# Shared expert tiles moved to fifth and sixth place, and ten modulation pieces moved from the end of layer 0's experts into DeltaNet heads 0 to 4

## The chip, the cores and the metric

The kernel runs on one core of a Trainium2 chip. The metric is the device time of one execution in microseconds (us); before the change it is 1547.13 us, the median of three runs (1544.36 to 1551.98). All data is float32.

## What is computed

The reference is one inference step of a two-layer model on 128 context tokens and 512 latent tokens of 1024 features (five tiles of 128 tokens):

```python
for layer in range(2):
    mod = split(silu(cond) @ w_mod[layer] + b_mod[layer], 6)     # one row for c_ctx, one for c
    h = rms_norm(x, g1) * (1 + mod[1]) + mod[0]
    m = attention_and_conv(h) if layer == 0 else bidirectional_gated_deltanet(h)   # 8 heads each
    x = x + mod[2] * m
    h = rms_norm(x, g2) * (1 + mod[4]) + mod[3]
    x = x + mod[5] * hier_moe(h)                                  # 16 experts, 2 per token
```

Two parts of it matter here. `hier_moe` sends each token to two of 16 experts (1024 to 256 features by a gate and an up matrix, back by a down matrix). `silu(cond) @ w_mod[1]` is the modulation of layer 1: a product of two rows (the two conditionings) with a matrix of 1024 x 6144. Columns 0 to 2047 of it (`mod[0]`, `mod[1]`) are needed as layer 1 begins, the rest only when the DeltaNet is done.

## The kernel before

The program is written by hand: five instruction streams (TensorE `pe`, VectorE `dve`, ScalarE `act`, GpSimd `pool`, SyncE `sp`), each a chain of stage functions, and semaphores between them. Each stream runs in order, so a wait holds up everything behind it on its engine. `sp` issues most of the loads; `pool` issues the indirect gathers and scatters.

**Experts** (`moe_sp`, `moe_pool`, `moe_pe`, `moe_act`, `moe_dve`, once per layer). The experts are ranked by load. The tokens of ranks 0 to 11 have a tile of up to 128 tokens each; ranks 12 and 13 share one tile, 64 tokens each, and 14 and 15 another: 14 tiles, followed by a loop for surplus tokens that runs at least once. For a tile, `pool` gathers the tokens from `h2d` (L1720), `pe` transposes them (L1786), multiplies by gate and up (L1794, shared tile L1814) and by down (L1805, shared tile L1834), `dve` weights the result into `yb` (L1881, function `y_out`) and `pool` adds it to `ysum` in memory by a scatter (L1724). A shared tile is scattered in two halves. Each scatter waits until the one before it has landed, since two may add to one row; there are three `yb` buffers, so `y_out` of tile t waits for the scatter of tile t - 3. Weights of 3 MB per expert go to four slots; the load for place i waits until the tile that used the slot, `tile_of[i - 4]`, is through (L1651, L1652, L1655). `tile_list` sets the order of the tiles in both layers; before, the shared ones stand seventh and eleventh. In the loop at the end `pool` gathers and scatters once more and then waits for that scatter (L1717); then all engines meet, and `comb_sp` (L1957) reads `ysum` back.

**Modulation pieces.** `w_mod` is loaded in pieces of 512 columns by half of the rows (1 MB) and multiplied by `block_rows` (L343): 16 matmuls for a piece, each a weight load of 2 columns and 128 moving columns; the trace shows a float32 matmul as two records. Thirty pieces run in earlier gaps. The last ten, columns 3584 to 6143 of layer 1, are loaded by `late_load` (L329) behind the last expert weights on `sp`, into slots that the experts have left, and multiplied by `late_steps` behind the surplus tile on `pe`. ScalarE copies them out first thing in `comb0_act`; `heads_pool` begins with `finish_rows` (bias, scale, four stores; L400, L404, L406) and `load_gate_rows`.

**DeltaNet heads** (`heads_pe`, `heads_act`, `heads_dve`, `heads_pool`, `heads_sp`, eight heads in a row). A head begins with `levels`: a triangular inverse by four levels of 32 x 32 blocks (L2345), where `pe` and `dve` take turns (L2759, L2766). `fill(n)` puts chunks of the next head's projection (L2283) between the two halves of a level. Then five steps of the recurrence follow (L2415 to L2434). `sp` loads, per head, two states, the next but one head's weights (`head_weights`, L2064, three loads of 512 KB, when the head before has been projected), and stores two states (L2093); `decay_rows` (L2069) sits ahead.

Of the kernel before, what the change touches and what calls it, by code (L numbers as in the profile page):

```python
# [22 lines left out]
P = 128  # L23
# [30 lines left out]
NFULL = 12  # L54
# [63 lines left out]
def build_program(nc, I, O):  # L118
    with ExitStack() as ctx:
        def sb(name, shape, dt=F32):  # L120
# [14 lines left out]
                 "hd_kT": ("mod_vecT", 4), "hd_tkn": ("mod_col_mm", 4), "hd_kk": ("mod_step_mm", 40),  # L135
                 "hd_cp": ("mod_vec_ev", 4), "hd_silu": ("cond_ready", 1), "hd_rk": ("in_hT_act", 10), "hd_knT": ("mod_raw", 6),
# [4 lines left out]
                 "hd_rows": ("in0_w_lat", 16), "hd_states": ("in0_w_glu", 32), "mod_late_w0": ("mod_step_w0", 240), "mod_late_w1": ("mod_step_w1", 240)}  # L141
# [72 lines left out]
        phase_no = {}  # L214
# [38 lines left out]
        def load_act(act):  # L253
# [38 lines left out]
        def step_psum(i):  # L292
# [7 lines left out]
            return bank(7, P, n % 3 * P) if n < 3 else bank(7, P, (n - 3) * P) if n < 7 else bank(0, P)  # L300
# [22 lines left out]
        def late_load(sp, i):  # L323
            l, b, half = step_block(i)
            j = i - MSTEP_LATE
            what, n = LATE_FREE[j]
            sp.wait_ge(S({"gu": "moe0_gu_mm", "x": "moe0_xT", "dn": "moe0_dn_mm"}[what]), n)
            w = I["w_mod"][l].rearrange("(k p) n -> p k n", p=P)
            sp.dma_start(step_slot(i).rearrange("p (k n) -> p k n", k=4),  # L329
                         w[:, 4 * half:4 * half + 4, b * 512:(b + 1) * 512]).then_inc(S(f"mod_late_w{j // LATE_FIRST}"), 16)  # L330

        def late_steps(pe, part):
            count_wait(pe, f"mod_late_w{part}", 16 * LATE_FIRST)
            for i in range(MSTEP_LATE + LATE_FIRST * part, MSTEP_LATE + LATE_FIRST * (part + 1)):
# [2679 lines left out]
```

## Time and profile before

| What | Value |
|---|---|
| Runs | 1547.13 us median (1544.36, 1547.13, 1551.98) |
| Profiled execution | 1549.61 us; its span from first to last instruction 1547.5 us |
| TensorE busy | 1397.3 us (90%), mean granted clock 0.971 |
| VectorE, ScalarE, GpSimd busy | 814.2 us (53%), 470.1 us (30%), 205.1 us (13%) |
| DMA | 265.45 MB, mean 172 GB/s |
| Experts of layer 0 and 1 | first scatter at 437.6 and 1361.5 us, end at 623.5 and 1535.9 us |
| Heads | from 678 to 1198 us, 60 to 64 us each |

A timeline row reads: start and length in us, engine, line, operation, output <- inputs, shape, count of records merged, and in brackets the idle time ahead of it with what ended it ("issue" is idle time that nothing in the profile explains). A wait row reads: who waited for whom, us in total, times, longest.

### The profile page before, as it was taken

How to read it: one execution, taken by the hardware profiler on the slowest of the kernel's cores; microseconds unless marked ns; L12 is line 12 of the kernel's file. 1: busy time of each engine (PE TensorE's matmuls, PEld its weight loads, DVE VectorE, ACT ScalarE, POOL GpSimd, SP SyncE). 2: the span in 40 equal slices, each digit the busy share in tenths (PEclk: the TensorE clock that was granted, in tenths of full speed). 3: DMA queues.
4: the chain of work that ended last, by engine and by line, in shares of the span. 5: the costliest groups of instructions: out<-in, count | busy, mean ns of one | idle time of the engine just before them, and what ended most of it. 6: DMA issues, size and time to landing. Idle time of an engine off the chain costs nothing.

```text
span 1547.5 us, 33618 instructions
## 1 busy us (share of the span) xinstructions
PE 1397.3 (90%) x14422; PEld 964.2 (62%) x14422; DVE 814.2 (53%) x1604; ACT 470.1 (30%) x1057; POOL 205.1 (13%) x199
## 2 busy tenths in 40 slices
PE   4999989999899997779998898998988999899993
PEld 3555557745487776456776776776755445587772
DVE  2377678736633432535666565665653726544331
ACT  3101755512100000544555544554522202100000
POOL 2200020101321212131011010110100001312221
PEclk9999999999999998889999999999999999999997
DMA  9954673222799999521101201111010432899985
GB/s 344 339 168 136 201 236 121 72 109 109 253 369 360 386 368 299 158 90 41 46 22 49 64 23 47 52 37 60 6 61 4 163 127 104 294 367 374 380 288 132
DMA packets 103412, 265.45 MB, mean 172 GB/s; under 512 B 7648, under 2 KB 37608, under 8 KB 93888
## 3 DMA queue, kind: packets, MB, share of 16 engines
q1 hardware_dynamic: 88096, 206.22, 36.7%
q0 software_dynamic: 15168, 57.08, 12.9%
q8 instruction: 114, 1.87, 0.5%
q14 instruction: 34, 0.28, 0.1%
HBM read 235.29 MB, written 35.32 MB: 175 GB/s over the span
## 4 chain that ended last, share of the span: by engine, by line
PE 61%; DMA 13%; DVE 11%; issue 7%; ACT 4%; DVEq 2%; POOL 1%; POOLq 0%; ACTq 0%; SPq 0%
DMA ysum<-arena,small 11%; PE psum L983 8%; PE psum L2283 8%; PE psum L1794 5%; PE psum L635 5%; PE psum L2345 4%; PE psum L1805 3%; PE psum L2295 2%; PE psum L2842 2%; PE psum L343 2%; PE psum L533 2%; PE psum L999 2%; PE psum L1010 1%; PE psum L1022 1%; DVE modN L2655 1%
## 5 line engine op out<-in xcount | busy, mean ns | idle before, releaser
L2283 PE MATMUL psum<-hT,ring 128*128 128x384 f32 (+1 forms) x736 | 242.9, 455 | 0.7 <-ACTq L218 0.7
L2283 PEld LDWEIGHTS psum<-hT,ring 128*128 128x128 f32 x736 | 129.1, 195 | 35.4 <-issue 3.9
L1794 PEld LDWEIGHTS psum<-arena,ring 128*128 128x128 f32 x1024 | 119.0, 196 | 12.3 <-issue 10.3
L1794 PE MATMUL psum<-arena,ring 128*128 128x128 f32 x1024 | 120.5, 280 | 4.1 <-DVE arena L1873 4.1
L1915 DVE TENSOR_TENSOR arena<-arena,psum 128x256 f32<-128x256 f32 x30 | 12.6, 421 | 191.0 <-PE psum L1794 166.5
L792 DVE SCALAR_TENSOR_TENSOR arena<-arena,params_sb 128x655 f32<-128x655 f32 x120 | 106.1, 906 | 6.3 <-issue 0.9
L2345 PEld LDWEIGHTS psum<-arena 32*32 32x32 f32 x5120 | 54.7, 109 | 65.7 <-issue 38.0
L1724 POOL DMA_INDIRECT ysum<-arena,small x34 | 57.6, 1693 | 263.4 <-DMA ysum<-arena,small 138.2
L2345 PE MATMUL psum<-arena 32*32 32x32 f32 x5120 | 63.6, 198 | 30.4 <-issue 18.7
L983 PE MATMUL psum<-ring,arena 128*128 128x512 f32 x160 | 72.6, 608 | 1.0 <-ACTq L218 1.0
L635 PE MATMUL psum<-hT,ring 128*128 128x512 f32 (+1 forms) x256 | 72.1, 438 | 0.7 <-ACT modN L463 0.7
L1894 ACT ACTIVATE arena<-psum 128x256 f32<-128x256 f32 x30 | 11.5, 384 | 200.6 <-PE psum L1794 173.0
L983 PE MATMUL psum<-ring,hT 128*128 128x512 f32 x160 | 70.7, 596 | 1.2 <-ACTq L218 1.2
L1873 ACT COPY arena<-psum 128x512 f32<-128x512 f32 x30 | 17.6, 586 | 167.0 <-PE psum L1786 167.0
L2822 POOL TENSOR_TENSOR arena<-arena,consts_sb 128x640 f32<-128x640 f32 x8 | 10.5, 1317 | 383.7 <-PE psum L2395 383.4
L1805 PE MATMUL psum<-ring,arena 128*128 128x512 f32 x128 | 57.8, 594 | 1.3 <-DVE arena L1915 1.3
L635 PEld LDWEIGHTS psum<-hT,ring 128*128 128x128 f32 x256 | 38.3, 191 | 30.8 <-issue 30.8
L983 PEld LDWEIGHTS psum<-ring,arena 128*128 128x128 f32 x160 | 30.1, 194 | 36.5 <-issue 34.7
L983 PEld LDWEIGHTS psum<-ring,hT 128*128 128x128 f32 x160 | 29.7, 190 | 36.1 <-issue 34.6
L1305 DVE TENSOR_TENSOR arena<-psum,modG 128x512 f32<-128x512 f32 x20 | 13.8, 689 | 69.7 <-PE psum L983 69.7
L1881 DVE SCALAR_TENSOR_TENSOR arena<-psum,small,junk 128x512 f32<-128x512 f32 x60 | 42.8, 748 | 11.0 <-PE psum L1805 7.0
L1794 PEld LDWEIGHTS psum<-arena 128*128 128x128 f32 x384 | 43.8, 192 | 2.9 <-issue 2.9
(517 smaller groups left out, 2753.5 us busy)
## 6 DMA issues: line engine op xcount, KB each, us to landing
arena<-in_w_mod SPq DMA_DIRECT2D x18, 1024.0 KB, 5.3
ring<-in_m_w_gate SPq DMA_DIRECT2D x18, 1024.0 KB, 7.3
ring<-in_m_w_up SPq DMA_DIRECT2D x18, 1024.0 KB, 9.5
ring<-in_m_w_down SPq DMA_DIRECT2D x18, 1024.0 KB, 10.9
ring<-in_w_mod SPq DMA_DIRECT2D x17, 1024.0 KB, 5.5
modN<-in_m_w_down SPq DMA_DIRECT2D x16, 1024.0 KB, 13.4
ring<-in_c_w_in SPq DMA_DIRECT2D x24, 512.0 KB, 6.4
arena<-in_m_w_gate SPq DMA_DIRECT2D x8, 1024.0 KB, 8.4
```

What stands on the lines that cost most here:

```text
L343: m = pe.matmul(out[32 * j:32 * j + 2, :], cond[:, k, :], w[:, c0:c0 + P], start=(k == 0), stop=(k == KC - 1))
L533: m = pe.matmul(bank(t, LAT), hT[:, k, tok(t)], ring[:, 0, k * LAT:(k + 1) * LAT], start=(k == 0), stop=(k == KC - 1))
L635: m = pe.matmul(out, ring[:, s, c0:c0 + P], hT[:, k, o:o + n], start=(k == 0), stop=(k == KC - 1))
L792: m = dve.scalar_tensor_tensor(out=acc[:, fc, :], in0=src, scalar=conv_w(fc, k), in1=acc[:, fc, :], op0=ALU.mult, op1=ALU.add)
L983: m = pe.matmul(out_bank(l, n), lhs[:, k, tok(t)], ring[:, OUT_SLOT[l][nb], k * 512:(k + 1) * 512], start=(k == 0), stop=(k == KC - 1))
L999: m = pe.matmul(bank(b, n0), qT[0:QK, h, tok(qt)], kT[0:QK, h, k0 * P:k0 * P + n0], start=True, stop=True)
L1724: pool.indirect_dma_start(out=ysum[l], out_offset=bass.IndirectOffsetOnAxis(ap=idx, axis=0), in_=yb[q][part, :], in_offset=None, compute_o ...
L1794: m = pe.matmul(bank((2, 4)[half] + (1, 3)[half] * q, P, f * P), gu_slot[s][:, c0:c0 + P], xgT[:, q, k, :], start=(k == 0), stop=(k == KC ...
L1805: m = pe.matmul(bank(5 + nb), hidT[:, q, k, :], dn_slot[s][:, k * D + nb * 512:k * D + nb * 512 + 512], start=(k == 0), stop=(k == 1))
L1881: dve.scalar_tensor_tensor(out=yb[q][:, c], in0=bank(5 + half), scalar=w, in1=gate_row[:, c], op0=ALU.mult, op1=ALU.mult).then_inc(S(f"moe ...
L2283: m = pe.matmul(bank(un % 2, w), ring[:, s, c0k:c0k + P], hT[:, k, o:o + w], start=(k == 0), stop=(k == KC - 1))
L2345: m = pe.matmul(bank(b, 32, 32 * i)[QD(q), :], lhs(5 * g + i, q), rhs(5 * g + i, q), start=True, stop=True)
```

## The change

`tile_list` puts the shared tiles (`NFULL`, `NFULL + 1`) fifth and sixth, in both layers. The ten late pieces leave the end of layer 0's experts. They become five blocks of eight rows of `w_mod` (2 MB in five loads, semaphore `late_w`), one for each of heads 0 to 4: 12, 12 and 8 matmuls at three places in levels 3 and 4 of the head, summed in a free quarter of PSUM bank 3, and copied out by ScalarE behind `inverse_blocks`. The block of head 0 is loaded ahead of the heads; that of head h + 1 once head h's is multiplied (`late_mm`, which uses the semaphore of `ln_tok` again). `finish_rows` and `load_gate_rows` go from the start of `heads_pool` to its end. The two copies at the head of `comb0_act` go.

```diff
-        tile_list = [0, 1, 2, 3, 4, 5, NFULL, 6, 7, 8, NFULL + 1, 9, 10, 11]
+        tile_list = [0, 1, 2, 3, NFULL, NFULL + 1, 4, 5, 6, 7, 8, 9, 10, 11]
...
+        LATE_HEADS = (MSTEP - MSTEP_LATE) // 2
+        late_slot = [ring[:, 0, 3072:4096], ring[:, 1, 3072:4096], at(15360, 1024), ring[:, 2, 640:1152], ring[:, 2, 3200:3712]]
+        LATE_K = [(0, 3), (3, 6), (6, 8)]
...
+        def late_load(sp, h):
+            if h >= 1:
+                count_wait(sp, "late_mm", h)
+            l, b, _ = step_block(MSTEP_LATE + 2 * h)
             w = I["w_mod"][l].rearrange("(k p) n -> p k n", p=P)
+            k = 0
+            for slot in late_slot:
+                n = slot.shape[1] // 512
+                sp.dma_start(slot.rearrange("p (k n) -> p k n", k=n), w[:, k:k + n, b * 512:(b + 1) * 512]).then_inc(S("late_w"), 16)
+                k += n
+
+        def late_rows(pe, h, part):
+            if part == 0:
+                count_wait(pe, "late_w", 16 * len(late_slot) * (h + 1))
+                if h >= 1:
+                    count_wait(pe, "late_raw", h)
+            for k in range(*LATE_K[part]):
+                m = block_rows(pe, late_row(k), bank(3, P, 2 * P), k, k + 1)
+            if part == len(LATE_K) - 1:
+                m.then_inc(S("late_mm"), 1)
...
-            if l == 0:
-                for i in range(MSTEP_LATE, MSTEP):
-                    late_load(sp, i)
...
-            if l == 0:
-                late_steps(pe, 0)
-                arrive(pe, "pe")
-                late_steps(pe, 1)
-                for other in ("act", "dve", "pool"):
-                    pe.wait_ge(S(f"{other}_phase_done"), phase_no["moe0"])
-            else:
-                barrier(pe, "pe", "moe1")
+            barrier(pe, "pe", f"moe{l}")
...
             decay_rows(0)
+            late_load(sp, 0)
             for h in range(H):
...
+                if h + 1 < LATE_HEADS:
+                    late_load(sp, h + 1)
                 for c, name in ((2, "new_sf"), (3, "new_sb")):
...
                         fill(2 if lev == 1 else 1)
+                        if lev >= 3 and h < LATE_HEADS:
+                            late_rows(pe, h, 2 * (lev - 3))
...
                         fill(2)
+                        if lev == 3 and h < LATE_HEADS:
+                            late_rows(pe, h, 1)
...
                 inverse_blocks(h)
+                if h < LATE_HEADS:
+                    count_wait(act, "late_mm", h + 1)
+                    act.copy(raw_row[:, (3 + h) * P:(4 + h) * P], bank(3, P, 2 * P)).then_inc(S("late_raw"), 1)
                 if more:
                     take_unit(n, 1)
```

TensorE, levels 3 and 4 of head 0, before (L2345 the blocks, L2283 the projection of the next head; order rows count a float32 matmul once):

```order
L2345 MATMUL psum<-arena 32x32 x40
L2283 MATMUL psum<-hT,ring 128x384
L2345 MATMUL psum<-arena 32x32 x40
L2283 MATMUL psum<-hT,ring 128x384 x2
L2345 MATMUL psum<-arena 32x32 x40
L2283 MATMUL psum<-hT,ring 128x256
L2345 MATMUL psum<-arena 32x32 x40
L2283 MATMUL psum<-hT,ring 128x256 x2
```

and now (L2338 the blocks, L2276 the projection, L347 the modulation):

```order
L2338 MATMUL psum<-arena 32x32 x40
L2276 MATMUL psum<-hT,ring 128x384
L347 MATMUL psum<-ring,small 2x128 x12
L2338 MATMUL psum<-arena 32x32 x40
L2276 MATMUL psum<-hT,ring 128x384 x2
L347 MATMUL psum<-ring,small 2x128 x4
L347 MATMUL psum<-arena,small 2x128 x8
L2338 MATMUL psum<-arena 32x32 x40
L2276 MATMUL psum<-hT,ring 128x256
L347 MATMUL psum<-ring,small 2x128 x8
L2338 MATMUL psum<-arena 32x32 x40
L2276 MATMUL psum<-hT,ring 128x256 x2
```

Thirty-two matmuls came in behind the fills, three times ahead of a half of a level.

SyncE's queue in the loop over heads, before:

```order
L2084 DMA ring<-in_state_fwd 128x128 [waits hd_sv]
L2084 DMA ring<-in_state_bwd 128x128
L2064 DMA ring<-in_c_w_in 128x8x128 [waits hd_pj]
L2064 DMA ring<-in_c_w_in 128x8x128 x2
L2093 DMA out_new_sf<-ring 128x128 [waits hd_fin]
L2093 DMA out_new_sb<-ring 128x128 [waits hd_fin]
L2069 DMA hbuf<-gcd 128x1280 [waits hd_d]
```

and now (`ln_tok` is `late_mm`):

```order
L2076 DMA ring<-in_state_fwd 128x128 [waits hd_sv]
L2076 DMA ring<-in_state_bwd 128x128
L2055 DMA ring<-in_c_w_in 128x8x128 [waits hd_pj]
L2055 DMA ring<-in_c_w_in 128x8x128 x2
L329 DMA ring<-in_w_mod 128x2x512 [waits ln_tok]
L329 DMA ring<-in_w_mod 128x2x512
L329 DMA arena<-in_w_mod 128x2x512
L329 DMA ring<-in_w_mod 128x512 x2
L2087 DMA out_new_sf<-ring 128x128 [waits hd_fin]
L2087 DMA out_new_sb<-ring 128x128 [waits hd_fin]
L2060 DMA hbuf<-gcd 128x1280 [waits hd_d]
```

The five loads stand between the weights and the stores, and wait for the products of the same head's levels.

## Rows read from the trace of the kernel before

**Rows 1.** The page, part 4: the chain that ended last, shares by line.
```profile
DMA ysum<-arena,small 11%; PE psum L983 8%; PE psum L2283 8%; PE psum L1794 5%; PE psum L635 5%; PE psum L2345 4%; PE psum L1805 3%; PE psum L2295 2%; PE psum L2842 2%; PE psum L343 2%; PE psum L533 2%; PE psum L999 2%; PE psum L1010 1%; PE psum L1022 1%; DVE modN L2655 1%
```

**Rows 2.** Timeline of POOL, experts of layer 0: scatters and the last wait.
```profile
483.45 1.59 POOL L1724 DMA_INDIRECT ysum<-arena,small  x1 [8.58 <-DVE arena L1881]
...
506.91 1.46 POOL L1724 DMA_INDIRECT ysum<-arena,small  x1 [9.13 <-DVE arena L1881]
516.23 2.22 POOL L1724 DMA_INDIRECT ysum<-arena,small  x1 [7.87 <-DMA ysum<-arena,small]
...
527.87 2.01 POOL L1724 DMA_INDIRECT ysum<-arena,small  x1 [8.12 <-DMA ysum<-arena,small]
...
613.73 1.61 POOL L1724 DMA_INDIRECT ysum<-arena,small  x1 [0.16 <-issue]
...
623.32 0.19 POOL L1717 TENSOR_TENSOR small<-consts_sb 128x1 f32<-128x1 f32 x1 [6.04 <-DMA ysum<-arena,small]
```

**Rows 3.** Timeline of POOL, experts of layer 1: the same places.
```profile
1430.84 1.46 POOL L1724 DMA_INDIRECT ysum<-arena,small  x1 [9.13 <-DVE arena L1881]
...
1527.26 1.59 POOL L1724 DMA_INDIRECT ysum<-arena,small  x1 [0.16 <-issue]
...
1535.66 0.19 POOL L1717 TENSOR_TENSOR small<-consts_sb 128x1 f32<-128x1 f32 x1 [5.06 <-DMA ysum<-arena,small]
```

**Rows 4.** Timeline of PE, end of layer 0's experts: surplus tile, then late pieces.
```profile
593.36 1.96 PE L1786 MATMUL psum<-consts_sb,arena 128*128 128x128 f32 x8 [6.20 <-DMA arena<-h2d,small]
596.61 10.18 PE L1794 MATMUL psum<-arena,ring 128*128 128x128 f32 x64 [1.29 <-DVE arena L1873]
...
611.01 1.93 PE L343 MATMUL psum<-ring,small 128*2 128x128 f32 x64
```

**Rows 5.** Timeline of PE, end of layer 1's experts: surplus tile.
```profile
1511.38 1.09 PE L1786 MATMUL psum<-consts_sb,arena 128*128 128x128 f32 x8 [0.28 <-DMA arena<-h2d,small]
1513.76 7.41 PE L1794 MATMUL psum<-arena,ring 128*128 128x128 f32 x64 [1.29 <-DVE arena L1873]
```

**Rows 6.** Timeline of DVE, layer 1: last half of the surplus tile's result.
```profile
1525.58 0.75 DVE L1881 SCALAR_TENSOR_TENSOR arena<-psum,small,junk 128x512 f32<-128x512 f32 x1 [0.97 <-PE psum L1805]
```

**Rows 7.** Windows: us, busy time of each engine, PEclk, DMA share, GB/s.
```profile
590.00:600.00 10.00, 5.35 (x24) 4.96 (x25) 3.00 (x6) 0.59 (x1) 1.58 (x1) 0.61 1.06 352
```

**Rows 8.** DMA issues from 558 to 595 us: count, KB each, median us to landing.
```profile
ring<-in_w_mod SPq DMA_DIRECT2D x3, 1024.0 KB, 18.8
```

**Rows 9.** DMA issues from 513 to 518 us, weights behind a shared tile.
```profile
ring<-in_m_w_gate SPq DMA_DIRECT2D x1, 1024.0 KB, 14.1
```

**Rows 10.** Timeline of PE, level 3 of head 1.
```profile
769.28 0.91 PE L2283 MATMUL psum<-hT,ring 128*128 128x384 f32 x2
770.13 1.03 PE L2345 MATMUL psum<-arena 32*32 32x32 f32 x80
771.09 1.56 PE L2283 MATMUL psum<-hT,ring 128*128 128x384 f32 x4
```

**Rows 11.** Timeline of DVE, the same level.
```profile
769.04 0.68 DVE L2759 TENSOR_TENSOR arena<-psum,consts_sb 128x160 f32<-128x160 f32 x2 [2.05 <-PE psum L2345]
```

**Rows 12.** Timeline of PE in layer 0: one piece between other matmuls.
```profile
84.44 1.05 PE L343 MATMUL psum<-arena,small 128*2 128x128 f32 x32
85.42 7.13 PE L635 MATMUL psum<-hT,ring 128*128 128x512 f32 x16
```

**Rows 13.** Waits of PE from 755 to 1036 us, heads 1 to 5.
```profile
PE psum L2345 <- issue: 8.8, 8, 2.7
```

**Rows 14.** Timeline of SP: weights of head 3, as head 1 begins.
```profile
755.53 2.31 SPq L2064 DMA_DIRECT2D ring<-in_c_w_in  x3
```

**Rows 15.** Timeline of ACT, head 1: the copy behind `inverse_blocks`.
```profile
784.49 0.37 ACT L2515 COPY modN<-psum 128x256 f32<-128x256 f32 x1 [0.20 <-PE psum L2283]
```

**Rows 16.** Timeline of DVE, head 0: two taps beside `finish_rows`, and two later.
```profile
663.23 2.95 DVE L2658 SCALAR_TENSOR_TENSOR modN<-modN,params_sb 128x641 f32<-128x641 f32 x2
...
690.63 1.85 DVE L2658 SCALAR_TENSOR_TENSOR modN<-modN,params_sb 128x641 f32<-128x641 f32 x2
```

More of the change, by code:

```diff
@@ L134, in build_program @@
                  "cb_y0": ("mod_w0", 16), "cb_y1": ("mod_w1", 16), "cb_y2": ("mod_w2", 16), "cb_y3": ("mod_w3", 16), "cb_y4": ("mod_vec", 64),
-                 "hd_kT": ("mod_vecT", 4), "hd_tkn": ("mod_col_mm", 4), "hd_kk": ("mod_step_mm", 40),
-                 "hd_cp": ("mod_vec_ev", 4), "hd_silu": ("cond_ready", 1), "hd_rk": ("in_hT_act", 10), "hd_knT": ("mod_raw", 6),
+                 "hd_kT": ("mod_vecT", 4), "hd_tkn": ("mod_col_mm", 4), "hd_kk": ("mod_step_mm", 30),
+                 "hd_cp": ("mod_vec_ev", 4), "hd_silu": ("cond_ready", 1), "hd_rk": ("in_hT_act", 10), "hd_knT": ("mod_raw", 4),
                  "hd_conv": ("mod_col", 3), "hd_kn": ("in_hT_dve", 10),
@@ L299, in step_psum @@
                 return bank(7, P, n * P) if n < 4 else bank(3, P, (n - 4) % 4 * P)
-            return bank(7, P, n % 3 * P) if n < 3 else bank(7, P, (n - 3) * P) if n < 7 else bank(0, P)
+            return bank(7, P, n % 3 * P)
         def mod_sp(sp):
@@ L321, in step_load @@
                          w[:, 4 * half:4 * half + 4, b * 512:(b + 1) * 512]).then_inc(S(f"mod_step_w{i % 2}"), 16)
[L323 to L327, printed above, removed]
-            w = I["w_mod"][l].rearrange("(k p) n -> p k n", p=P)
[L329 to L334, printed above, removed]
-                l, b, half = step_block(i)
-                block_rows(pe, step_slot(i), step_psum(i), 4 * half, 4 * half + 4).then_inc(S("mod_step_mm"), 1)
+        def late_load(sp, h):
+            if h >= 1:
+                count_wait(sp, "late_mm", h)
+            l, b, _ = step_block(MSTEP_LATE + 2 * h)
+            w = I["w_mod"][l].rearrange("(k p) n -> p k n", p=P)
+            k = 0
[12 more added lines that the diff above has]
+                m.then_inc(S("late_mm"), 1)
         def block_rows(pe, w, out, k0, k1):
@@ L1964, in comb0_act @@
             act.activation(view(small, 1099, 1), C("eps"), ACT.Sqrt)
-            raw_out(act, MSTEP, raw_row[:, 3 * P:7 * P], bank(7))
-            act.copy(raw_row[:, 7 * P:8 * P], bank(0, P)).then_inc(S("mod_raw"), 1)
             def square(t):
@@ L2116, in gates_pe @@
             unread_products(pe, 3)
-            pe.wait_ge(S("mod_raw"), 6)
             for t in range(NT):
@@ L2812, in heads_pool @@
             pool.drain()
-            pool.wait_ge(S("mod_bias"), 320)
-            finish_rows(pool, 1, 3, 8)
-            pool.wait_ge(S("mod_stored"), 192)
-            load_gate_rows(pool, 1, 2, "mod_bc")
             for h in range(H):
@@ L2825, in heads_pool @@
                 pool.tensor_tensor(NTm, A, rep(betam[:, h, :], P, 2), ALU.mult).then_inc(S("hd_masked"), 1)
+            pool.wait_ge(S("mod_bias"), 320)
+            count_wait(pool, "late_raw", LATE_HEADS)
+            finish_rows(pool, 1, 3, 8)
+            pool.wait_ge(S("mod_stored"), 192)
+            load_gate_rows(pool, 1, 2, "mod_bc")
             barrier(pool, "pool", "heads1")
```

9 lines of the change are left out of this document (2 added, 7 removed).

## The prediction

> **What bounds the kernel now.** I read the chain of waits on the page first, then its order in time, then the timelines of single engines in the two expert stages and in the heads. TensorE holds most of the chain, but the largest single entry is not a matmul: the scatters into `ysum` take 11% [rows 1]. The timeline of GpSimd shows where. Up to the scatter at 483.45 us each scatter waits for VectorE (L1881), so the stage runs at TensorE's pace. From the first shared tile, at 506.91, each waits for the landing of the one before it: 516.23, 527.87 and so on, 9.3 and 11.6 us apart [rows 2].
>
> The same program text runs twice, so the end of layer 1's experts shows what the end of layer 0's costs without the late pieces. From the first scatter of the seventh tile to the last wait of the stage it is 623.32 - 506.91 = 116.4 us in layer 0 [rows 2] and 1535.66 - 1430.84 = 104.8 us in layer 1 [rows 3]. The difference of 11.6 us has its place in the rows of TensorE: in layer 0 the surplus tile waits 6.20 us for its gather, and its gate and up products then take 10.18 us [rows 4], against 0.28 and 7.41 us in layer 1 [rows 5]. In that stretch the DMA engines are full (share 1.06) and the granted clock is 0.61, a mixture of the two levels of 2.4 and 1.2 GHz, behind the wait [rows 7]; the loads of `w_mod` that fill them need 18.8 us to land [rows 8]. The late products themselves lie beside the last scatter [rows 4] and cost the chain nothing.
>
> In the heads it is the other way round. In level 3 of head 1 TensorE's fill begins at 769.28, its blocks at 770.13, the next fill at 771.09, each as the last one ends [rows 10], while VectorE has waited 2.05 us for TensorE [rows 11]. There TensorE is the path.
>
> **The change part by part.** The sum is made against the profiled execution, 1549.61 us, which stands 2.48 us above the median of the runs.
>
> Late pieces out of layer 0's experts: without ten loads of 1 MB the end should look like that of layer 1, -11.6 us. What would be late next is the scatter of the surplus tile, as in layer 1. Behind the stage nothing follows that the late products held up: the copies in `comb0_act` go with them.
>
> Shared tiles fifth and sixth: their scatters are two each, so the chain of scatters is busy from the fifth tile, at 483.45, instead of the seventh. The third scatter from there comes at best after 9.3 + 11.6 = 20.9 us, against 506.91 - 483.45 = 23.5 us before [rows 2]; ten scatters follow from it in either order, the third included. So the chain gains up to 2.6 us. It is not worth that much: the surplus tile's result is complete at 1525.58 + 0.75 = 1526.33, its scatter goes at 1527.26 [rows 3, 6], and TensorE before it waited 0.28 us [rows 5]. TensorE's pace stays, so at most 0.9 + 0.3 = 1.2 us is to be had in each layer; I take half, -0.6 us, twice. Against it stands the weight queue. Behind a shared tile a gate matrix lands 14.1 us after its issue [rows 9]; two such tiles in a row add their delays, and I bound the landing by twice that, 28 us. It is due three tiles later, 3 x 11.5 us by the pace of the scatters, so TensorE should not wait. Were each of ten scatters 0.3 us slower for it, the layer would lose 3 us; that is my other end. Together -1.2 us, between -2.4 and +6.
>
> Late products in the heads: 32 matmuls per head. Where a piece of 16 stands between other matmuls today, it begins at 84.44 and the next work begins at 85.42, so it takes 0.98 us [rows 12]. Ten pieces are 9.8 us, all on the path, since the three places in levels 3 and 4 lie where TensorE never waits [rows 10, 11]. The lower end is a piece that hides in part: TensorE waited 8.8 us on "issue" in heads 1 to 5 [rows 13], and slower products could let such stalls shrink by perhaps a third, 3 us. The upper end is 11 us, for three seams instead of two per head. I take +9.8 us.
>
> Their loads: the first block goes ahead of the heads, where SyncE's queue has time. The other four go out in heads 0 to 3 as level 4 begins, ahead of two small stores that are due later, so nobody waits for the queue. The product comes a head later, some 50 us, against 18.8 us for the slowest landing seen [rows 8]. But such bursts have a price: three loads of 1.5 MB in all go at 755.53 as a head begins [rows 14], and in five heads TensorE stood for 8.8 us in all, 2.7 at most, with nothing that the profile can name [rows 13], some 6 us after each burst. I read these as instructions that come late because the loads are in their way. Four new bursts cost between nothing and 4 x 2.7 = 10.8 us. I take 0.5 us each, +2.0, nearer the low end, because behind level 4 only a fraction of the dense 32 x 32 blocks is left to fetch.
>
> On this point the Trainium skill speaks, in "Runtime: NRT & Kernel Launch", section Instruction fetch mechanics: the sequencer prefetches by its own DMA queue in blocks of 16 KiB, and this is hidden, since instructions are dispatched slower than they arrive. By that page this term would be nothing and the sum 2 us lower; the stalls of rows 13 speak against it for this kernel.
>
> ScalarE's copy of 128 x 128 goes where the engine had 0.20 us to spare [rows 15]; with some 0.27 us by my estimate from the 0.37 us of that twice as wide copy, five of them cost 0.07 us each, +0.3 us. `finish_rows` leaves the start of head 0, where two taps of VectorE took 2.95 us instead of 1.85 [rows 16], and goes behind GpSimd's last mask in head 6, where VectorE runs taps again: -1.1 and +1.1, together 0. GpSimd is then free for the whole of head 7, so its stores and the gate rows are done before the stage ends.
>
> The sum: -11.6 - 1.2 + 9.8 + 2.0 + 0.3 = -0.7 us. That is 1548.9 for the profiled execution and **1546.4 us** against the median. What the end of layer 0's experts gives, the heads take back. About 0.5%, 7.7 us, is what a measurement of this kernel can tell from no change.
>
> **The rivals.**
> - *Slower, by late instructions.* Each of the four new bursts stalls TensorE as long as the longest stall seen, 2.7 us [rows 13], and the clock falls behind it as it did behind the wait in rows 7. Price: 10.8 instead of 2.0 us, and 0.5 us of slow clock each, +10.8: 1557 us. It is slower than the bound from about 2.6 us per burst. For it: every burst of a head's weights has such a stall near. Against: fewer dense instructions follow.
> - *Faster, because the products hide.* If levels 3 and 4 have slack that the rows don't show, or the products replace stalls, most of the 9.8 us is free: 1546.4 - 9.8 = 1537 us. It is faster than the bound if over 70% hides. Against it: VectorE waits for TensorE there, not the reverse [rows 11].
> - *Instructions come in time.* The new bursts stand where enough instructions are already in, no stall appears, and the time is 1546.4 - 2.0 = 1544.4 us, still no change. The page of the Trainium skill named above would have it so. Against it: the stalls of rows 13 behind the bursts that exist.
> - *The experts don't get shorter.* Two shared tiles in a row fill the DMA engines so that the scatter chain stays the bound to the end in both layers: -11.6 + 6 instead of -12.8, 1553.6 us. For it: the engines are already full beside the scatters, and bytes don't get fewer. Against it: the chain starts earlier by as much.
>
> **How the numbers follow.** My forecast, no change at 1546.4, has 0.48; instructions in time 0.14; experts not shorter 0.13, of which a fifth lies above the bound; slower by late instructions 0.10; hidden products 0.15. That makes faster 0.15, slower 0.10 + 0.03 = 0.13, same 0.72. The range is 1539 to 1555 us: it takes in the first three cases with the bounds of their terms, and leaves out most of the two outer ones, 0.2 in all.
>
> **What would show it.** In the new profile the last wait of layer 0's experts should stand some 128 us behind the scatter of the fifth tile's first half, as in layer 1; the surplus tile's gate and up at about 7.4 us, no wait for its gather over 1 us. Each of heads 0 to 4 should be about 2 us longer than before in levels 3 and 4, heads 5 to 7 as long as before. "Issue" rows of TensorE behind level 4 of heads 0 to 3 would carry the burst's price. I am wrong in the pieces if heads 0 to 4 grow by less than 1 us or more than 4 us, and wrong in the experts if a matmul there waits for a weight load or layer 1's stage changes by over 3 us.

## The result: slower by 0.6%, and where the time went

| Kernel | Median of 20 runs | Range |
|---|---|---|
| before | 1548.67 us | 1539.05 to 1560.43 |
| changed | 1559.07 us | 1550.51 to 1562.91 |

The ratio is 1.0061, with a 95% interval of 1.0043 to 1.0078: about 9.5 us slower. The forecast was no change, 1546.4 us, in a range of 1539 to 1555 us; it was wrong. The profiled execution has a span of 1558.8 us, 11.3 us more than that of before. It is one execution: its mean granted clock is 0.958, that of the 20 runs 0.965 on average (0.956 to 0.972, the longer runs mostly at the lower clock). The trace of before has 0.971, 39 further runs of it 0.968. So the two traces show more loss of clock than an average pair of runs does.

First the experts. In the timeline of GpSimd of the changed kernel, the scatters of layer 0 from the fifth tile's first half to the stage's last wait, and of layer 1 the first scatter and the last wait:

```profile
483.33 1.45 POOL L1725 DMA_INDIRECT ysum<-arena,small  x1 [9.12 <-DVE arena L1875]
492.27 1.61 POOL L1725 DMA_INDIRECT ysum<-arena,small  x1 [7.49 <-DMA ysum<-arena,small]
...
601.93 1.60 POOL L1725 DMA_INDIRECT ysum<-arena,small  x1 [0.45 <-issue]
...
608.94 0.19 POOL L1718 TENSOR_TENSOR small<-consts_sb 128x1 f32<-128x1 f32 x1 [3.88 <-DMA ysum<-arena,small]
...
1374.79 1.61 POOL L1725 DMA_INDIRECT ysum<-arena,small  x1 [9.98 <-DVE arena L1875]
...
1547.36 0.19 POOL L1718 TENSOR_TENSOR small<-consts_sb 128x1 f32<-128x1 f32 x1 [4.72 <-DMA ysum<-arena,small]
```

The chain of scatters now begins at 483.33, and the stage ends 125.6 us later (128 was expected). From the first scatter (at 437.60 us before and 436.94 now) to the last wait [rows 2] layer 0's stage shrinks from 185.7 to 172.0 us, layer 1's (from 1361.54 before) [rows 3] from 174.1 to 172.6. In the timeline of TensorE the surplus tile's gate and up products of both layers answer to [rows 4, 5]:

```profile
588.66 7.41 PE L1795 MATMUL psum<-arena,ring 128*128 128x128 f32 x64 [1.64 <-DVE arena L1867]
...
1526.16 7.41 PE L1795 MATMUL psum<-arena,ring 128*128 128x128 f32 x64 [1.29 <-DVE arena L1867]
```

Layer 0 now has the 7.41 us of layer 1, and the wait of 6.20 us for the gather is gone. On the page's chain the scatters fell from 11% [rows 1] to 7%:

```profile
PE psum L2276 9%; PE psum L987 8%; PE psum L1795 7%; DMA ysum<-arena,small 7%; PE psum L639 5%; PE psum L2338 4%; PE psum L1806 4%; PE psum L347 3%; PE psum L2288 3%; PE psum L2843 2%; PE psum L537 2%; PE psum L1003 2%; PE psum L1815 1%; PE
```

So the experts gave what they should, and the heads took far more. The windows of heads 0 to 4 (us, busy time of each engine, then granted clock, DMA share, GB/s), from the first 32 x 32 block of a head to that of the next, first of the kernel before:

```profile
693.92:756.70 62.78, 58.38 (x1010) 44.26 (x1010) 38.92 (x96) 31.01 (x78) 4.92 (x3) 0.95 0.14 40
756.70:817.11 60.41, 55.46 (x1009) 42.96 (x1009) 38.50 (x95) 31.70 (x79) 4.92 (x3) 1.00 0.16 44
817.11:877.07 59.96, 55.43 (x1010) 42.88 (x1010) 38.65 (x95) 31.64 (x79) 4.92 (x3) 1.00 0.16 44
877.07:939.17 62.10, 56.58 (x1009) 44.02 (x1009) 38.50 (x95) 32.04 (x79) 4.91 (x3) 0.97 0.16 43
939.17:1002.40 63.23, 56.67 (x1010) 44.15 (x1010) 38.63 (x95) 31.72 (x79) 4.92 (x3) 0.97 0.15 42
```

and of the changed kernel:

```profile
677.36:740.53 63.17, 58.80 (x1073) 44.78 (x1073) 38.95 (x96) 31.04 (x79) 4.91 (x3) 0.97 0.24 74
740.53:807.36 66.83, 61.46 (x1074) 47.07 (x1074) 37.21 (x95) 31.94 (x80) 4.92 (x3) 0.92 0.24 71
807.36:878.45 71.09, 64.29 (x1074) 49.52 (x1074) 36.19 (x95) 31.95 (x80) 4.92 (x3) 0.88 0.23 67
878.45:945.56 67.11, 61.32 (x1073) 47.43 (x1073) 37.82 (x95) 32.20 (x80) 4.92 (x3) 0.92 0.24 71
945.56:1009.56 64.00, 58.86 (x1073) 44.80 (x1074) 38.57 (x95) 31.74 (x80) 4.92 (x3) 0.97 0.15 41
```

Heads 0 and 4 grew by 0.4 and 0.8 us, heads 1, 2 and 3 by 6.4, 11.1 and 5.0: 23.7 us in all, where 12.1 were forecast. All five have the same 32 products. What sets the three apart is the granted clock: 1.00, 1.00 and 0.97 before, 0.92, 0.88 and 0.92 now. With two levels, head 2 at a mean of 0.88 spent 2 x 0.12 x 71.09 = 17 us at 1.2 GHz. I call such time "half clock" below, and add it up from windows of 2 us.

The timeline of TensorE in head 2 of the changed kernel shows the place:

```profile
813.81 0.21 PE L2338 MATMUL psum<-arena 32*32 32x32 f32 x1 [3.23 <-issue]
...
828.87 0.62 PE L347 MATMUL psum<-ring,small 128*2 128x128 f32 x16
829.42 1.16 PE L2338 MATMUL psum<-arena 32*32 32x32 f32 x80
...
835.41 0.47 PE L2383 MATMUL psum<-arena 32*32 32x32 f32 x10 [2.07 <-issue]
...
838.79 2.03 PE L2392 MATMUL psum<-ring,arena 64*64 64x64 f32 x20
...
845.72 1.06 PE L2418 MATMUL psum<-arena 128*128 128x128 f32 x4
```

beside the same work in head 2 of the kernel before:

```profile
840.38 1.20 PE L2395 MATMUL psum<-ring,arena 64*64 64x64 f32 x20
...
844.89 0.71 PE L2421 MATMUL psum<-arena 128*128 128x128 f32 x4 [0.50 <-DVE arena L2785]
```

and the loads on SyncE's queue in the changed kernel:

```profile
806.20 2.58 SPq L2055 DMA_DIRECT2D ring<-in_c_w_in  x3
829.55 0.88 SPq L329 DMA_DIRECT2D ring<-in_w_mod  x2
```

Two bursts go out in one head. The weights at 806.20 are followed by a stall of 3.23 us that ends 7.6 us later, the late block at 829.55 by one of 2.07 us that ends 5.9 us later. Behind the second the work of L2392 takes 2.03 us instead of 1.20: half clock. There the head loses its time: 13.7 of its 17 us of half clock follow the second stall. In head 1 6.8 of 10.2 us follow the late stall; in head 3 all 10.2 us follow the stall of 2.60 us at its start.

The rest of the 11.3 us: 2.2 us less between the experts and head 0, 2.8 more in heads 5 and 6, 3.3 more from head 7 to layer 1's experts, 1.0 less at the two ends.

### The profile page after: what moved, and what is told of

It is laid out like the page before. It is cut to its first block, busy times and chain, and to the rows that moved or that the text cites. A ratio compares the mean times of both kernels' runs of the same rounds, so it can differ in the third digit from the quotient of the medians.

```text
span 1558.8 us, 33639 instructions
## 1 busy us (share of the span) xinstructions
PE 1410.6 (90%) x14422; PEld 973.4 (62%) x14422; DVE 809.5 (52%) x1604; ACT 470.2 (30%) x1060; POOL 202.7 (13%) x199
## 3 DMA queue, kind: packets, MB, share of 16 engines
q0 software_dynamic: 15168, 57.08, 12.9%
q8 instruction: 114, 1.87, 0.5%
## 4 chain that ended last, share of the span: by engine, by line
PE 67%; DVE 10%; DMA 9%; issue 6%; ACT 5%; DVEq 2%; POOL 0%; POOLq 0%; ACTq 0%; SPq 0%
PE psum L2276 9%; PE psum L987 8%; PE psum L1795 7%; DMA ysum<-arena,small 7%; PE psum L639 5%; PE psum L2338 4%; PE psum L1806 4%; PE psum L347 3%; PE psum L2288 3%; PE psum L2843 2%; PE psum L537 2%; PE psum L1003 2%; PE psum L1815 1%; PE psum L1014 1%; PE psum L1026 1%
## 5 line engine op out<-in xcount | busy, mean ns | idle before, releaser
L2276 PE MATMUL psum<-hT,ring 128*128 128x384 f32 (+1 forms) x736 | 248.7, 463 | 1.4 <-issue 0.7
L2276 PEld LDWEIGHTS psum<-hT,ring 128*128 128x128 f32 x736 | 131.5, 199 | 36.7 <-issue 4.8
L1795 PEld LDWEIGHTS psum<-arena,ring 128*128 128x128 f32 x896 | 101.8, 192 | 10.9 <-issue 8.8
L1795 PE MATMUL psum<-arena,ring 128*128 128x128 f32 x896 | 102.9, 276 | 4.5 <-DVE arena L1867 4.5
L2338 PEld LDWEIGHTS psum<-arena 32*32 32x32 f32 x5120 | 55.7, 111 | 65.2 <-issue 41.7
L2338 PE MATMUL psum<-arena 32*32 32x32 f32 x5120 | 64.5, 200 | 33.0 <-issue 21.4
L987 PE MATMUL psum<-ring,arena 128*128 128x512 f32 x160 | 70.9, 596 | 1.0 <-ACTq L218 1.0
L1467 PE MATMUL psum<-consts_sb 128*128 128x512 f32 x90 | 46.4, 671 | 9.1 <-POOLq L218 9.1
L1806 PE MATMUL psum<-ring,arena 128*128 128x512 f32 x112 | 50.6, 594 | 1.3 <-DVE arena L1909 1.3
```

Source lines behind the costliest of these rows:

```text
L987: m = pe.matmul(out_bank(l, n), lhs[:, k, tok(t)], ring[:, OUT_SLOT[l][nb], k * 512:(k + 1) * 512], start=(k == 0), stop=(k == KC - 1))
L1467: pe.matmul(bank(4), ident, consts[:, 0:512], start=True, stop=True)
L1795: m = pe.matmul(bank((2, 4)[half] + (1, 3)[half] * q, P, f * P), gu_slot[s][:, c0:c0 + P], xgT[:, q, k, :], start=(k == 0), stop=(k == KC ...
L1806: m = pe.matmul(bank(5 + nb), hidT[:, q, k, :], dn_slot[s][:, k * D + nb * 512:k * D + nb * 512 + 512], start=(k == 0), stop=(k == 1))
L2276: m = pe.matmul(bank(un % 2, w), ring[:, s, c0k:c0k + P], hT[:, k, o:o + w], start=(k == 0), stop=(k == KC - 1))
L2338: m = pe.matmul(bank(b, 32, 32 * i)[QD(q), :], lhs(5 * g + i, q), rhs(5 * g + i, q), start=True, stop=True)
```

## The experiments

Two theories stood first. **Late instructions**: the loads make TensorE wait for its instructions, and the stall takes the clock down. **Products**: the narrow matmuls of L347 themselves are dear and pull the clock down. One table compares heads 0 to 4 of all runs, by one traced execution each (the five heads and their sum in us, issue waits of TensorE in them, half clock):

| Kernel | Late loads | Head's weights | Heads 0 to 4 | Sum | Issue | Half clock |
|---|---|---|---|---|---|---|
| before | none | at its start | 62.8 60.4 60.0 62.1 63.2 | 308.5 | 12.9 | 13.6 |
| changed | level 4 | at its start | 63.2 66.8 71.1 67.1 64.0 | 332.2 | 17.2 | 44.3 |
| e2 | left out | at its start | 63.1 64.3 64.3 65.4 62.6 | 319.7 | 12.9 | 17.0 |
| e3, 8 of 32 products | level 4 | at its start | 67.3 68.2 62.1 63.1 64.9 | 325.5 | 17.4 | 44.3 |
| e4 | mid head | at its start | 65.5 63.5 64.6 62.6 62.6 | 318.8 | 14.7 | 10.2 |
| e12 | level 4 in head 2 only | at its start | 64.6 62.0 71.2 66.8 62.9 | 327.4 | 14.6 | 34.0 |
| e7 | mid head | mid head | 62.0 60.3 60.8 61.2 61.1 | 305.4 | 3.7 | 3.4 |
| e7 again | mid head | mid head | 62.4 61.0 60.7 61.8 62.6 | 308.6 | 6.0 | 6.8 |
| e9 | level 4 | mid head | 60.7 61.9 63.1 61.2 59.9 | 306.7 | 8.1 | 0.0 |
| e10 | level 4, 512 KB | mid head | 63.0 61.3 60.6 60.9 60.6 | 306.4 | 5.5 | 3.4 |
| e11 | level 4 | mid head, but head 2 | 61.5 61.6 64.5 65.6 60.2 | 313.4 | 9.5 | 13.6 |
| e5 | mid head | mid head, but z of head 7 | 62.8 60.7 60.0 60.7 60.8 | 304.9 | 3.9 | 3.4 |
| e1, tile order alone | none | at its start | 62.7 60.8 59.8 61.9 62.8 | 308.0 | 12.5 | 17.1 |
| e6, no late pieces | none | mid head | 60.6 58.0 57.8 59.4 59.0 | 294.7 | 4.3 | 3.4 |
| e8, no late pieces | none | mid head | 59.2 57.7 57.2 59.6 59.5 | 293.2 | 4.3 | 0.0 |
| e8 again | none | mid head | 60.3 58.2 57.8 58.8 58.9 | 294.0 | 3.5 | 3.4 |

**e2: no late loads for heads 1 to 4.**

```diff
-                count_wait(pe, "late_w", 16 * len(late_slot) * (h + 1))
+                count_wait(pe, "late_w", 16 * len(late_slot))
...
-                if h + 1 < LATE_HEADS:
-                    late_load(sp, h + 1)
```

> Leaves out the loads of the late blocks for heads 1 to 4; their products run on the rows of block 0. Theory late instructions (the 2 MB that go out behind level 4 of heads 0 to 3 make TensorE wait for its instructions some 6 us later, and the stall lets the clock fall for 7 to 14 us): the stalls of 1.56, 2.07 and 0.31 + 0.74 us behind level 4 of heads 1 to 3 go, these heads take 62 to 64 us instead of 66.8, 71.1 and 67.1, and the time is about 1541 us. Theory products (the 32 narrow matmuls of a head are themselves dear and pull the clock down): heads 1 to 3 stay within 1 us of 66.8, 71.1 and 67.1, and the time is about 1558 us.

The modulation that comes out differs, so layer 1's experts get other tokens (198.5 us instead of 172.6), and the time as a whole, 1570.94 us, says nothing; the heads stand ahead of that. The stalls of 1.56 and 2.07 us and those of head 3 are gone, heads 1 to 3 take 64.3, 64.3 and 65.4 us. That speaks for late instructions, though the heads missed 62 to 64: the stalls at the head's start stayed (3.06 us in head 2, where the changed kernel has 3.23 and the kernel before 1.47).

**e3: 8 of the 32 products.**

```diff
-        LATE_K = [(0, 3), (3, 6), (6, 8)]
+        LATE_K = [(), (), (0, 7)]
-            for k in range(*LATE_K[part]):
+            for k in LATE_K[part]:
```

> Keeps all loads and leaves out 24 of the 32 late matmuls of each of heads 0 to 4. Theory late instructions: the stalls behind level 4 of heads 1 to 3 stay, and only about 1.5 us per head goes, so about 1551 us. Theory products: heads 1 to 3 fall back to within 1.5 us of the kernel before (60.4, 60.0, 62.1 us), about 1537 us.

Again only the heads count (layer 1's experts 199.3 us). The sum is 325.5: 6.7 us went with three quarters of the products, and the half clock is the same 44.3 us. The products are not what lowers it; e2, with all 32 of them, has 17.0 us. But the stalls did not stay where I expected them: 2.15 and 2.52 us behind level 4 of heads 0 and 1, none in heads 2 and 3. With fewer instructions ahead of them the bursts hit other heads.

**e4 and e5: the loads in mid head.** First the late blocks, then the weights as well, go behind the state stores and the next decay rows.

```diff
                 if h + 1 < H:
                     decay_rows(h + 1)
+                if 1 <= h < LATE_HEADS:
+                    late_load(sp, h)
+                if h >= 1:
+                    next_weights(h - 1)
...
-                if h + 1 < LATE_HEADS:
-                    late_load(sp, h + 1)
```

`next_weights(h)` holds the lines that issued the weights of head h + 2, or a half of z, at the start of head h; its two lines here are in e5 alone, where head 7's load of z stays at its start:

```diff
-                if h + 2 < H:
-                    head_weights(h + 2)
-                else:
...
+                if h + 1 == H:
+                    next_weights(h)
```

> Moves the loads of the late blocks from the end of level 4 to behind the state stores and the decay rows, some 15 us later, where TensorE runs large products. Theory late instructions, in the form that loads hurt only beside dense 32 x 32 blocks: as without the loads, heads 1 to 3 at 62 to 64 us, about 1541 us. In the form that loads hurt wherever they stand: a stall of 1 to 2 us turns up some 6 us behind the new place, about 1555 us. Theory products: about 1558 us.

> As the run with the late blocks in mid head, and the 1.5 MB of a head's weights (and the first 2 MB of the z matrix) go from the start of a head to the same place in mid head. Theory late instructions: the stalls at the head starts (1.4 to 3.2 us) go too, issue time in the heads falls from some 21 us to under 8 and the half clock stretches from 64 us to under 20, about 1526 us. If the stalls at the head starts come from the dense blocks alone, whatever the loads: about 1541 us. Theory products: about 1558 us.

e4: 1545.77 us, ratio 1.0012 (0.998 to 1.0043); e5: 1527.01 us, ratio 0.9872 (0.9822 to 0.9923). e4 gives back what the change lost, though it stands 5 us above its forecast; e5 came within 1 us of its own. The dense blocks alone stall little: with no load beside them the issue time of heads 0 to 4 is 3.9 us in e5, the longest wait 1.2 us.

**e1: the tile order alone, in the kernel before.**

```diff
-        tile_list = [0, 1, 2, 3, 4, 5, NFULL, 6, 7, 8, NFULL + 1, 9, 10, 11]
+        tile_list = [0, 1, 2, 3, NFULL, NFULL + 1, 4, 5, 6, 7, 8, 9, 10, 11]
```

> The kernel before with the shared tiles fifth and sixth and nothing else. By the sum: each expert stage 0.6 to 2 us shorter, about 1544.5 us. Rival, experts don't get shorter (the weight loads collide with the earlier scatters): 1550 us or more.

1543.16 us, ratio 0.9975 (0.9946 to 1.0005). The stages took 185.5 and 173.1 us, 0.2 and 1.0 less than before, in the one traced execution (1556.15 us, the longest of its ten). "Experts don't get shorter" falls, and the gain is no larger than the sum had it.

**e6, e7, e8: which loads, with and without the late pieces.** e6 is the kernel before with e5's two edits on `next_weights`. e7 is e5 with head 7's load of z behind its state stores too:

```diff
-                if h + 1 == H:
-                    next_weights(h)
...
+            next_weights(H - 1)
             count_wait(sp, "hd_states", 32 * H)
```

e8 is e6 with this edit and that of e1.

> The kernel before, in which only the weights of a head (and the first 2 MB of the z matrix) go from the start of a head to mid head. Theory late instructions: the issue time of TensorE in heads 0 to 5 falls from 13.7 us to under 5, seven heads take about 415 to 420 us instead of 433.9, about 1530 us. Rival, the stalls come from the dense blocks alone and mattered only beside the late products: within 4 us of 1547.

> The run with all loads in mid head, and the second 2 MB of the z matrix too go from the start of head 7 to behind its state stores. Theory late instructions: the stall of 2.89 us at the start of head 7 and the half clock behind it go, about 1523.5 us. Rival, dense blocks alone: 1527 us.

> The kernel before with the new tile order and all of a head's loads in mid head, the ten late pieces still at the end of layer 0's experts. By the sum's terms (end of layer 0's experts 11.6 us longer, heads 0 to 4 together 9.8 us shorter): within 3 us of the run with everything in mid head, 1522 to 1528 us. Rival, products that hide where no instruction is late: heads 0 to 4 as long as there, about 1536 us.

e6: 1528.45 us, 0.9902 (0.9869 to 0.9934). e7: 1527.30 us, 0.9896 (0.986 to 0.9932), no better than e5 by its interval. e8: 1520.23 us, 0.9852 (0.9797 to 0.9907), the shortest. So the weights at the head's start already cost the kernel before some 15 us. And with few stalls the windows of heads 0 to 4 (3.7 and 4.3 us of issue), here of e7 and of e8, give the price of the products:

```profile
678.14:983.56 305.42, 288.31 (x5365) 221.45 (x5365) 193.07 (x472) 158.66 (x395) 24.58 (x15) 0.99 0.24 71
```

```profile
689.85:983.05 293.20, 275.98 (x5046) 214.09 (x5046) 193.09 (x472) 157.91 (x390) 24.59 (x15) 1.00 0.17 45
```

305.42 - 293.20 = 12.2 us, all of it busy time of TensorE (12.3). They do not hide.

Both ran again on one chip:

> The run with everything in mid head, again, beside the next on one chip. By the traces of both the late products cost heads 0 to 4 12.2 us and the end of layer 0's experts gains 10.9 us, so it should stand within 3 us of the next; if the products were a loss, 5 us or more behind it.

> The kernel before with new tile order and all loads of a head in mid head, again: 1520 to 1527 us, and within 3 us of the run before it if the change's second part is worth nothing either way.

e7: 1524.34 us, 0.9861 (0.9834 to 0.9887); e8: 1521.20 us, 0.9842 (0.9811 to 0.9872). They are 3.1 us apart, just over the 3 us set for it, and the first runs of the two were 7.1 us apart, e8 the shorter both times. The intervals overlap in both pairs, so a loss isn't shown, but moving the pieces into the heads is no gain even where few instructions are late: the heads pay 12.2 and 14.6 us for the 11 that the experts gain. (The 14.6 holds 2.5 us more of issue waits in e7 again than in e8 again.)

**e9: the late loads alone back behind level 4**, in e7.

```diff
-                if 1 <= h < LATE_HEADS:
-                    late_load(sp, h)
...
+                if h + 1 < LATE_HEADS:
+                    late_load(sp, h + 1)
```

> The run with everything in mid head, in which only the loads of the late blocks go back behind level 4, where the change has them. Theory late instructions, each burst by itself: stalls of 0.7 to 2.5 us turn up some 6 us behind level 4 in two or three of heads 0 to 3, with half clock behind them, and heads 0 to 4 grow together by 10 to 15 us, about 1540 us. Rival, a burst hurts only where another has emptied the store of instructions earlier in the same head: heads within 3 us in all, about 1528 us, as my sum's term of 2.0 us had it.

This missed, and taught most. The median is 1528.13 us, 0.991 (0.9878 to 0.9942): the rival's number. Yet the stalls came, in length as in the changed kernel. The waits of TensorE for "issue" in heads 0 to 4 (us, times, longest), of the changed kernel, behind level 4:

```profile
PE psum L2383 <- issue: 2.1, 1, 2.1
PE psum L2392 <- issue: 1.6, 1, 1.6
```

and of e9:

```profile
PE psum L2388 <- issue: 2.1, 1, 2.1
PE psum L2281 <- issue: 1.9, 1, 1.9
PE psum L2397 <- issue: 1.6, 1, 1.6
```

What differs in the traces is the clock behind them. Windows of 12 us behind the stall of head 2, the changed kernel and then e9:

```profile
835.36:847.36 12.00, 11.95 (x107) 9.97 (x108) 4.90 (x12) 4.21 (x12) 4.92 (x3) 0.50 0.12 46
```

```profile
828.50:840.50 12.00, 11.07 (x128) 8.53 (x125) 10.37 (x19) 6.85 (x17) 4.92 (x3) 1.00 0.11 38
```

The same stall of 2.07 and 2.08 us, and behind it 1.2 GHz in one kernel, 2.4 GHz in the other. At the full clock TensorE soon waits for VectorE again, as in heads without a late stall. Rows of e9's head 2:

```profile
828.35 0.34 PE L2388 MATMUL psum<-arena 32*32 32x32 f32 x10 [2.08 <-issue]
...
834.80 0.71 PE L2423 MATMUL psum<-arena 128*128 128x128 f32 x4 [0.50 <-DVE arena L2790]
...
839.22 0.75 PE L2423 MATMUL psum<-ring,arena 128*128 128x128 f32 x4 [0.43 <-DVE ring L2706]
```

Heads 1 to 3, which hold these 5.5 us of late stalls, take 2.7 and 3.9 us more than in the two traces of e7; heads 0 and 4 take less, so that the sums don't show it (306.7 against 305.4 and 308.6). Where the weights stall each head's start, four bursts cost about 13 us by the traces (332.2 against 318.8 in e4 and 319.7 in e2).

The runs do not bear out so large a contrast. The traced execution of e9 is the shortest of its five, which go from 1526.34 to 1537.50 us; the two longest have a clock of 0.967, the six of e7 again 0.969 to 0.976. By the ratios e9 is 0.0049, or 7.6 us, above e7 again on the same chip, and the changed kernel is above e4 by as much (1.0061 against 1.0012), each give or take some 6 us. So by the runs the four bursts cost about 7.6 us in either place, and that the clock holds behind e9's stalls is shown for one execution alone.

**e10: a quarter of each late burst**, in e9: for heads 1 to 4 only the first 512 KB.

```diff
-            for slot in late_slot:
+            for slot in late_slot[:1] if h >= 1 else late_slot:
...
-                count_wait(pe, "late_w", 16 * len(late_slot) * (h + 1))
+                count_wait(pe, "late_w", 16 * (len(late_slot) + h))
```

> The run with the late loads behind level 4, which loads only the first 512 KB of each 2 MB block for heads 1 to 4; products run on old rows for the rest, so only the heads are compared. If the time that the data takes on the DMA engines counts: stalls under 0.6 us behind level 4 and heads 0 to 4 within 4 us of the run with everything in mid head. If the issue of a burst counts and not its bytes: the same stalls as with 2 MB.

The outputs differ, and only the heads are compared. Behind level 4 there is one stall of 0.66 us, in head 0, where e5 has 0.68 us with no load beside it, and one of 0.39 us in heads 1 to 3, where e9 has 1.56, 2.08 and 1.86. The size of the burst counts; as the edit leaves one load of five, it doesn't part the bytes from the number of loads. For the time it decides little, since the whole burst cost little in e9's trace.

**e11 and e12: two stalls in one head.** e11 is e9 with the weights of one head at the start of head 2 again; e12 is e4 with the late loads of head 2 alone behind level 4.

```diff
-                if h >= 1:
+                if h >= 1 and h != 3:
                     next_weights(h - 1)
...
+                if h == 2:
+                    next_weights(2)
```

```diff
-                if 1 <= h < LATE_HEADS:
+                if h in (1, 2, 4):
                     late_load(sp, h)
...
+                if h == 2:
+                    late_load(sp, 3)
```

> The run with the late loads behind level 4 and all else in mid head, in which head 2 alone gets its 1.5 MB of weights at its start again, as in the changed kernel. Theory pair (a late stall costs much only where another stall at the head's start came before, because then the clock stays at the lower level behind it): head 2 grows from 63.1 to 68 us or more with over 10 us of half clock, heads 1, 3 and 4 stay within 1.5 us of 61.9, 61.2 and 59.9. Theory sum (each stall costs its own length): head 2 grows by 1.5 to 3 us, without half clock behind level 4.

> The run with only the late blocks in mid head (weights at the head starts), in which the burst of head 2 alone goes back behind level 4. Theory pair: head 2 grows from 64.6 to about 71 us, with some 14 us of half clock behind level 4, as in the changed kernel; heads 1, 3 and 4 stay within 1.5 us of 63.5, 62.6 and 62.6. Theory sum: head 2 takes about 66.5 us.

e12 (1546.31 us in its one run) made the changed kernel's head 2 again. The windows of heads 2 and 3 of e4:

```profile
804.20:868.82 64.62, 59.02 (x1074) 44.91 (x1074) 38.63 (x95) 31.80 (x80) 4.92 (x3) 0.97 0.25 73
868.82:931.37 62.55, 57.04 (x1074) 44.02 (x1074) 38.43 (x95) 32.13 (x80) 4.92 (x3) 1.00 0.26 77
```

and of e12:

```profile
802.89:874.09 71.20, 64.15 (x1074) 49.50 (x1074) 36.19 (x95) 31.98 (x80) 4.92 (x3) 0.88 0.22 67
874.09:940.91 66.82, 61.29 (x1073) 47.35 (x1074) 38.52 (x95) 32.22 (x80) 4.92 (x3) 0.92 0.24 72
```

One burst put back: head 2 grows by 6.6 us, as forecast. But head 3, which I expected to stay, grows by 4.3, and it has the stall that it had in e4. TensorE in head 3 of e4, and of e12:

```profile
877.00 0.31 PE L2338 MATMUL psum<-arena 32*32 32x32 f32 x11 [2.74 <-issue]
```

```profile
882.27 0.42 PE L2340 MATMUL psum<-arena 32*32 32x32 f32 x11 [2.74 <-issue]
```

2.74 us in both; none of that head's time is at half clock in e4, 10.2 us in e12. In e11 (1530.31 us in one run) the pair did not form: head 2 stalled for 3.18 us at its start and not behind level 4. There head 3 had the late stall, 2.13 us, with 6.8 us of half clock in it and no long stall at its own start; it took 65.6 us. So a pair in one head is one way to lose the clock and not the only one.

What is shown: loads beside the dense blocks stall TensorE (e2, e4, e5, e9), and a stall costs much when the clock falls behind it. In the traces with the late loads behind level 4 the clock fell behind a late stall where a load had stalled the start of the same head or of the one before (the changed kernel, e3, e12, e11), and not in e9's, where none had. With one execution of each that is no rule. Two executions of one program, e8 and e8 again, speak against it: neither has a load beside the dense blocks of head 6 (in the 18 us up to the stall the queues hold five instruction packets and nothing else), and there the one has a stall of 1.91 us and takes 64.8 us, the other a stall of 1.39 us and takes 60.3. The windows behind the two stalls:

```profile
1060.80:1074.40 13.60, 13.60 (x176) 10.33 (x176) 5.53 (x16) 5.75 (x13) 3.00 (x3) 0.51 0.01 2
```

```profile
1061.00:1074.40 13.40, 12.87 (x205) 9.82 (x204) 10.76 (x20) 8.98 (x20) 4.92 (x3) 1.00 0.01 3
```

So a stall that no load made can lower the clock as well. What stays open is the rule by which a stall lowers the clock at one time and not at another.

## Why the prediction was wrong, point by point

- **Late pieces out of the experts, -11.6 us: right.** With the new order and the late pieces in place layer 0's stage takes 182.8 and 183.3 us (e8 and again), without them 172.0 here and 171.9 to 174.4 in the experiments: -11, and -8 at the least.
- **Shared tiles, -1.2 us: right.** -0.2 and -1.0 us in e1's two stages, -1.6 in layer 1 of the changed kernel. The weights did not come late anywhere.
- **Products, +9.8 us: a little low.** 12.2 us with few stalls, and 14.6 with 2.5 us more of issue in it. By the rows the three groups of a head take 2.1 us, 10.4 in five; the other 2 us were not traced. That they lie on the path was right. By the sign that I set, growth of 1 to 4 us, all five heads fail: in heads 0 and 4, which grew by less, the kernel before had more half clock (6.8 against 3.4 us in head 0) and longer stalls (3.8 against 2.4 us in head 4).
- **Loads of the late pieces, +2.0 us: this step failed.** "I take 0.5 us each ... nearer the low end, because behind level 4 only a fraction of the dense 32 x 32 blocks is left to fetch." The stalls were 1.6 and 2.1 us in two heads and 1.0 in all in the third, 4.7 us instead of 2.0, and the price was about 7.6 us by the runs and 13.4 by the traces, in both against e4. The stall time of the five heads grew by 4.3 us (12.9 to 17.2); the rest, which I left out of the sum, is the clock. Half clock grew from 13.6 to 44.3 us, and against e4, with the same products, 2.5 us more of stalls and 34 us more of half clock made the heads 13.4 us longer: some 0.3 us for each us of it. I had the clock in the rival alone, at 0.5 us per burst. The rival "slower, by late instructions", with a chance of 0.10 and 1557 us, is what happened in direction and mechanism. That its number fits is in part luck: it had 10.8 us of stalls and 2.0 of clock, and the stalls were less than half of that.
- **What the trace of before had shown.** Its windows above have a clock of 0.97 in heads 3 and 4, where the two longest of the waits summed in [rows 13] and beside them stand (2.71 and 2.22 us). [rows 13] sums the waits of one line; with the lines beside it they are 11.9 us, not 8.8. I read such rows as lengths of waits, and did not ask what the same work cost behind them.
- **"Instructions come in time" fell.** The page of the Trainium skill that I cited, "Runtime: NRT & Kernel Launch", section Instruction fetch mechanics, has the fetch hidden. Here it is not hidden where a load runs beside dense blocks, and not wholly where none does: 12.9 us of issue in five heads before, 4.3 in e6. That these waits are for instructions is shown by the packets in the last section.
- **Small terms.** ScalarE's copy took the 0.27 us of my estimate. `finish_rows` went from head 0 to head 6 as forecast; there two taps of VectorE take what they took in [rows 16], and the fast pair stands in the kernel before (first row, before; second, changed):

```profile
1097.76 1.85 DVE L2658 SCALAR_TENSOR_TENSOR modN<-modN,params_sb 128x641 f32<-128x641 f32 x2
```

```profile
1106.56 2.96 DVE L2658 SCALAR_TENSOR_TENSOR modN<-modN,params_sb 128x641 f32<-128x641 f32 x2
```

With the loads priced at 7.6 to 13 instead of 2.0 and the products at 12 to 14.6 instead of 9.8, the sum would have been 8 to 16 us higher, 1554 to 1562; the measured ratio makes 1556.6 of the forecast's base of 1547.13.

## What to carry to other kernels

In this kernel a load belongs where the engine that it may starve runs few, large instructions: the same bytes some 37 us later, at no other cost, made the kernel before 1% faster (e6), and where they stood their price hid in rows called "issue". A stall can cost several times its length when the clock falls behind it; look at the granted clock in the windows behind the stalls that the kernel already has, and put that into the sum. A trace is one execution: before its clock is taken for the kernel's, set it beside the clock of the other runs. Work moved from a stage that waits for a DMA into one that TensorE bounds pays its full length there, and 12 us given for 11 is no gain.

## What was not expected of the hardware

- The stalls come back in the same place from run to run of the same heads (before and e1, head 3: 2.71 and 2.70 us; head 6: 3.27 and 3.25), but other instructions (e3) or another load (e11) ahead of them move them to another head.
- They go with the loads beside them: up to 3.2 us behind 1.5 MB of weights (head 2 of the changed kernel), up to 3.3 us behind 2 MB of z (head 6 before), up to 2.5 us behind a late burst of 2 MB (e3), 0.66 at most behind 512 KB (e10). By the page of the Trainium skill cited above, instructions come in pieces of 16 KB (114 for 1.87 MB in the row of the queue below, of the changed kernel).

```profile
q8 instruction: 114, 1.87, 0.5%
```

- The traces show the wait itself. Each of the 207 issue waits of TensorE over 0.3 us in the heads of all 16 traces ends 1.2 to 1.7 us after a packet of this queue has landed; of its other instructions there 12% start at such a distance. In head 2 of the changed kernel one packet lands at 828.35 us, the next starts at 832.97, lands at 833.95, and the stall ends at 835.41. The queues from 828.4 to 832.9 us, and from there to 834 us:

```profile
q1 hardware_dynamic: 327, 0.64, 49.9%
```

```profile
q1 hardware_dynamic: 212, 0.42, 98.6%
q8 instruction: 1, 0.02, 5.6%
```

- Behind level 4 in heads 1 to 3 of e9 a packet starts 4.8 to 5.3 us after the one before has landed, in e10, with a quarter of the burst, 2.6 to 3.3 us. Where in the DMA engines it is held up is not shown.

- A stall of 2.74 us left the clock at 2.4 GHz in one kernel and was followed by 10.2 us at 1.2 GHz in a head of another, with the same instructions on both sides of it (head 3 of e4 and e12; in e12 the clock had fallen in head 2 too).
